# Sums of the adaLN modulation as rows through DRAM, weighings one tile later, and a first output tile in halves

## The edit

Each quarter's sum is taken by two products with one row of output (`total`), behind the first two tiles of the next quarter (behind two convolution blocks for the last). VectorE copies the row out, and it goes through DRAM: out as a row, back as columns, bias and gains on VectorE (`row_of`), out again, and back into all partitions with a broadcasting load. The diagonals, their products and copies are gone. The weighings stand one tile later in VectorE's order, and the tap loads stand ahead of the fifth weighing's load instead of the third's. The ring of banded matrices has 8 slots, not 10. ScalarE runs a small SiLU ahead of the wait for the convolution, and the first output tile's SiLU, copy and rest are done in two halves. Declarations of tiles and semaphores are left out below.

```diff
-MSLOTS = 10
+MSLOTS = 8
 # SyncE
+            def store_total(q, h):
+                sp.wait_ge(total_done, ONE + 2 * q + h + 1)
+                sp.dma_start(mod_raw[q:q + 1, 512 * h:512 * h + 512], total_row[0:1, h, :]).then_inc(raw_stored, 16)
+            def load_total(q):
+                sp.wait_ge(raw_stored, 32 * q + 32)
+                sp.dma_start(modc[:, q, :], mod_raw[q].rearrange("(p k) -> p k", k=KT)).then_inc(modc_loaded, 16)
+            def store_row(q):
+                sp.wait_ge(vcol_done, q + 1)
+                sp.dma_start(mod_rows[q].rearrange("(p k) -> p k", k=KT), vcol[:, q, :]).then_inc(rows_stored, 16)
                 for n in range(2 * KT):
                     if q == 0 and n == 2:
+                        load_x(3)
+                    if q == 0 and n == 4:
                         load_small()
+                    if q > 0 and n in (3, 5):
+                        store_total(q - 1, n // 2 - 1)
+                    if q > 0 and n == 8:
+                        load_total(q - 1)
+                    if q > 0 and n == 14:
+                        store_row(q - 1)
...
+            store_total(NQ - 1, 0)
+            store_total(NQ - 1, 1)
+            load_total(NQ - 1)
             sp.wait_ge(v_done, ONE + NQ * QB)
             sp.dma_start(bout_row[:, :], b_out[0:1, :].partition_broadcast(P)).then_inc(bout_loaded, 16)
+            def load_row(j):
+                sp.dma_start(rows[:, j, :], mod_rows[(0, 2, 1)[j]:(0, 2, 1)[j] + 1, :].partition_broadcast(P)
+                             ).then_inc(rows_loaded[j], 16)
 # GpSimd
-            def diagonal(j):
...
-                pool.tensor_tensor(diag[:, j], ident[:, :].unsqueeze(2).to_broadcast([P, P, KT]),
-                                   cc.unsqueeze(1).to_broadcast([P, P, KT]), ALU.mult).then_inc(diag_done, 1)
 # ScalarE
+            act.activation(gap_a[:, :], epsc[:, :], ACT.Silu)
+            def silu_first():
+                act.wait_ge(zt_done, 1)
+                for h in range(2):
+                    for k in range(4 * h, 4 * h + 4):
+                        last = act.activation(s_full[:, k, :], ps[:, PZ + h, P * (k % 4):P * (k % 4) + P], ACT.Silu,
+                                              bias=col[:, 6, k:k + 1], scale=col[:, 5, k:k + 1])
...
+                    hi = act.activation(s_hi[:, 0, 4 * h:4 * h + 4, :], s_full[:, 4 * h:4 * h + 4, :], ACT.Copy)
+                    hi.then_inc(sh_done if h == 1 else sh_first, 1)
-            silu_tile(0, 0)
-            for j in range(4):
-                act.wait_ge(brow_tr, j + 1)
-                dst = rows[:, j, :] if j < 3 else h2[:, 0, :]
-                b0 = (PH, PR)[j % 2]
-                act.activation(dst, ps[:, b0:b0 + 2, :].rearrange("p b n -> p (b n)"), ACT.Copy).then_inc(rows_done, 1)
+            silu_first()
 # VectorE
+            def summed_row(q, h):
+                if q > 0:
+                    dve.wait_ge(raw_stored, 32 * q + 16 * h - 16)
+                dve.wait_ge(acc_row, 2 * q + (ONE + h + 1))
+                dve.tensor_copy(total_row[0:1, h, :], ps[0:1, MODB, :]).then_inc(total_done, 1)
             for i in range(NT):
                 if i + 3 < NT:
                     gained(i + 3)
                 if i + 2 < NT:
                     h_lo(i + 2)
-                weigh(0, 2 * i)
-                weigh(0, 2 * i + 1)
                 evacuate(0, i)
                 if i >= 1:
                     gate(0, i - 1)
+                    weigh(0, 2 * i - 2)
+                    weigh(0, 2 * i - 1)
             for k in range(4):
                 split_lo(1, k)
             gate(0, NT - 1)
+            weigh(0, 2 * NT - 2)
+            weigh(0, 2 * NT - 1)
             for q in range(1, NQ):
                 p = q - 1
-                column(p)
                 for i in range(NT):
-                    weigh(q, 2 * i)
-                    weigh(q, 2 * i + 1)
+                    if i > 0:
+                        weigh(q, 2 * i - 2)
+                    if i > 1:
+                        weigh(q, 2 * i - 1)
...
                     evacuate(q, i)
+                    if i < 2:
+                        summed_row(p, i)
+                    if i == 1:
+                        weigh(q, 1)
+                    if i == 6:
+                        row_of(p)
...
             p = NQ - 1
-            column(p)
...
             convolved(p, 0)
+            summed_row(p, 0)
...
             convolved(p, 1)
+            summed_row(p, 1)
...
+            def s_low_first(h):
+                dve.wait_ge(sh_done if h == 1 else sh_first, 1)
+                dve.tensor_tensor(s_lo[:, 0, 4 * h:4 * h + 4, :], s_full[:, 4 * h:4 * h + 4, :],
+                                  s_hi[:, 0, 4 * h:4 * h + 4, :].bitcast(F32),
+                                  ALU.subtract).then_inc(sl_done if h == 1 else sl_first, 1)
 # TensorE
-            def columns(q):
-                pe.wait_ge(acc_done, 2 * KT * q + (ONE + 2 * KT))
-                pe.wait_ge(modc_done, ONE + q)
-                for j in range(KT):
-                    last = pe.matmul(ps[:, MODB, 16 + j:17 + j], acc[:, bass.ds(j, P, step=KT)], ones[:, 0:1],
-                                     start=(j == 0), stop=True, skip_group_check=True)
-                last.then_inc(acc_col, 1)
+            def total(q, h):
+                pe.wait_ge(acc_done, 2 * KT * q + (ONE + 2 * KT - 1 + h))
+                pe.wait_ge(total_done, ONE + 2 * q + h)
+                pe.matmul(ps[0:1, MODB, :], ones[:, 0:1], acc[:, 512 * h:512 * h + 512],
+                          start=True, stop=True).then_inc(acc_row, 1)
                 for i in range(NT):
                     project(q, i)
+                    if i < 2:
+                        total(q - 1, i)
...
             for b in range(QB):
                 conv(NQ - 1, b)
+                if b < 2:
+                    total(NQ - 1, b)
...
-            for j in range(4):
-                pe.wait_ge(diag_done, j + 1)
...
-                for h in range(2):
-                    last = pe.matmul(ps[:, b0 + h, :], ones[:, :],
-                                     diag[:, j, 64 * h:64 * h + 64, :].rearrange("p j k -> p (j k)"),
-                                     start=True, stop=True)
-                last.then_inc(brow_tr, 1)
```

More of the change, by code:

```diff
@@ L119, in dit_layer @@
         pre = seq("pre", [P, 2, 2 * CQ], F32)
+        total_row = seq("total_row", [1, 2, 512], F32)
         assert off[0] <= top[0]
@@ L136, in dit_layer @@
         rows = seq("rows", [P, 3, D], F32)
-        diag = at("diag", [P, 4, P, KT], F32, R1 + 16 * KB)
         junk2 = at("junk2", [P, D], F32, R2 + 12 * KB)
@@ L155, in dit_layer @@
         gap_p = small("gap_p", [P, 1])
+        gap_a = small("gap_a", [P, 1])
         ssx = small("ssx", [P, NT])
@@ L163, in dit_layer @@
         sx = small("sx", [P, 2, 3])
-        vcol = small("vcol", [P, 3, KT])
+        vcol = small("vcol", [P, 4, KT])
         rwt = small("rwt", [P, KT, NE])
@@ L244, in dit_layer @@
         first_rows = nc.dram_tensor("first_rows", [2, P], F32).ap()
-        g3_rows = nc.dram_tensor("g3_rows", [P, D], F32).ap()
+        mod_raw = nc.dram_tensor("mod_raw", [4, D], F32).ap()
+        mod_rows = nc.dram_tensor("mod_rows", [4, D], F32).ap()
         ps = ctx.enter_context(nc.psum_tensor("ps", [P, 8, 512], F32))
@@ L283, in dit_layer @@
         acc_done = sem("acc_done")
-        acc_col = sem("acc_col")
+        acc_row = sem("acc_row")
+        total_done = sem("total_done")
+        raw_stored = sem("raw_stored")
+        modc_loaded = sem("modc_loaded")
         modc_done = sem("modc_done")
@@ L297, in dit_layer @@
         vcol_done = sem("vcol_done")
[L298 to L301, removed]
+        rows_stored = sem("rows_stored")
+        rows_loaded = [sem(f"rows_loaded{j}") for j in range(3)]
         stats_done = sem("stats_done")
@@ L309, in dit_layer @@
         zt_done = sem("zt_done")
+        s_first = sem("s_first")
+        sh_first = sem("sh_first")
+        sl_first = sem("sl_first")
         s_done = sem("s_done")
@@ L458, in _ @@
             load_x(2)
-            load_x(3)
             def load_ada(q, n):
@@ L500, in _ @@
                              w_out_t[:, 4 + 2 * h:6 + 2 * h, :]).then_inc(stage_loaded[h], 16)
+            store_total(NQ - 1, 0)
+            store_total(NQ - 1, 1)
+            load_total(NQ - 1)
             sp.wait_ge(v_done, ONE + NQ * QB)
             sp.dma_start(bout_row[:, :], b_out[0:1, :].partition_broadcast(P)).then_inc(bout_loaded, 16)
+            sp.wait_ge(rows_stored, 16 * (NQ - 1))
+            def load_row(j):
+                sp.dma_start(rows[:, j, :], mod_rows[(0, 2, 1)[j]:(0, 2, 1)[j] + 1, :].partition_broadcast(P)
+                             ).then_inc(rows_loaded[j], 16)
+            load_row(0)
             h2_out = h2_rows.rearrange("(a i) d -> a i d", i=NT)
@@ L517, in _ @@
             load_xr(1, 1, True)
-            sp.wait_ge(rows_done, 4)
```

(74 more changed lines are left out.)

## The computation

```python
mod = jax.nn.silu(c) @ w_ada[i] + b_ada[i]
sh1, sc1, ga1, sh2, sc2, ga2 = [m[:, None, :] for m in jnp.split(mod, N_MOD, axis=-1)]
h = modulate(x, g_mix_pre[i], sh1, sc1)
# conv_module: in-projection, gate, 31-tap depthwise convolution, layer norm, SiLU, out-projection
a, gt = jnp.split(h @ w_in + b_in, 2, axis=-1)
u = a * jax.nn.sigmoid(gt)
u = depthwise_conv(u, w_dw, b_dw)
u = jax.nn.silu(layernorm(u, ln_g, ln_b))
y = u @ w_out + b_out
x = x + ga1 * rmsnorm(y, g_mix_post[i])
tokens = modulate(x, g_ffn_pre[i], sh2, sc2).reshape(B * S, D)
f = grouped_moe(tokens, router_w, router_b, exp_w_gate[i], exp_w_up[i], exp_w_down[i])
x = x + ga2 * rmsnorm(f[:B * S].reshape(B, S, D), g_ffn_post[i])
```

## Where the time went without the edit

| what | value |
|---|---|
| time, median of 3 runs | 1013.51 us (1010.92 to 1016.17) |
| the profiled execution's own time | 1011.22 us |
| its span in the profile | 1009.5 us |
| mean granted TensorE clock | 0.926 of full speed |
| TensorE matmul busy | 842.0 us, 83% |
| VectorE / ScalarE / GpSimd busy | 574.8 / 401.5 / 397.7 us |

### Profiler output for the unedited kernel

One profiled execution on the slowest core, in us unless ns is written; L12 is line 12 of the kernel. 1 busy time (PEld: TensorE's weight loads), 2 busy tenths in 40 slices (PEclk: granted clock), 3 DMA queues, 4 the chain that ended last, 5 costly groups with the idle time before them and its releaser, 6 DMA issues.

```text
span 1009.5 us, 14514 instructions
## 1 busy us (share of the span) xinstructions
PE 842.0 (83%) x4145; PEld 701.8 (70%) x4146; DVE 574.8 (57%) x648; ACT 401.5 (40%) x524; POOL 397.7 (39%) x362
## 2 busy tenths in 40 slices
PE   2399899999999799996348999999999999989500
PEld 0188789889889578885336787777778778767400
DVE  2769656345565735454665778474535534567257
ACT  1231202001103344552226777474544545557242
POOL 2047243243245422223024667364424433444336
PEclk9999899999999899998559999999999999999755
DMA  8762532434322112134817999886755555663193
GB/s 308 309 179 84 178 82 81 135 73 137 88 64 84 63 42 79 67 100 188 336 49 285 357 352 378 347 305 242 269 221 208 207 216 204 224 266 124 48 366 138
DMA packets 50009, 188.85 MB, mean 187 GB/s; under 512 B 15793, under 2 KB 16433, under 8 KB 33585
## 3 DMA queue, kind: packets, MB, share of 16 engines
q1 hardware_dynamic: 43570, 168.42, 45.9%
q0 software_dynamic: 6400, 19.93, 5.6%
HBM read 171.02 MB, written 20.45 MB: 190 GB/s over the span
## 4 chain that ended last, share of the span: by engine, by line
PE 66%; DVE 11%; issue 6%; POOL 6%; DMA 4%; ACT 3%; SPq 2%; POOLq 1%; ACTq 0%; DVEq 0%
PE ps L1775 6%; PE ps L1737 4%; PE ps L1739 4%; PE ps L1738 4%; PE ps L1932 4%; PE ps L1956 4%; PE ps L1937 3%; PE ps L1958 3%; PE ps L1934 3%; PE ps L1935 3%; PE ps L1933 3%; PE ps L1957 3%; PE ps L1936 3%; PE ps L1827 3%; PE ps L1829 3%
## 5 line engine op out<-in xcount | busy, mean ns | idle before, releaser
L1036 ACT ACTIVATE pr_hi<-raw_gu 128x1024 fp32r (+1 forms) x128 | 132.2, 1057 | 83.9 <-PE ps L1937 56.1
L664 POOL TENSOR_TENSOR mx<-taps,eye 128x640 f32<-128x640 f32 x64 | 98.5, 1561 | 142.0 <-PE ps L1775 141.8
L1422 DVE TENSOR_TENSOR pr_lo<-raw_gu,pr_hi 128x1024 fp32r<-128x1024 f32 x96 | 115.5, 1244 | 64.2 <-ACT pr_hi L1036 63.9
L756 POOL TENSOR_TENSOR pr_lo<-raw_gu,pr_hi 128x1024 fp32r<-128x1024 f32 x32 | 78.6, 2457 | 135.2 <-ACT pr_hi L1036 128.5
L1737 PE MATMUL ps<-wi_hi,sp_hi 128*128 128x512 f32 x256 | 105.1, 410 | 2.4 <-DVE sp_lo L1202 2.4
L1739 PE MATMUL ps<-wi_hi,sp_lo 128*128 128x512 f32 x256 | 101.7, 397 | 0.0
L1738 PE MATMUL ps<-wi_lo,sp_hi 128*128 128x512 f32 x256 | 101.6, 397 | 0.0
L1419 DVE TENSOR_TENSOR pr_lo<-raw_d,pr_hi 128x1024 fp32r<-128x1024 f32 x48 | 64.7, 1381 | 63.8 <-ACT pr_hi L1030 63.8
L1030 ACT ACTIVATE pr_hi<-raw_d 128x1024 fp32r (+1 forms) x64 | 66.3, 1058 | 60.1 <-PE ps L1937 58.2
L932 ACT ACTIVATE pre<-pre 128x256 f32<-128x256 f32 x32 | 13.3, 416 | 192.7 <-DVE pre L1255 192.7
L1956 PE MATMUL ps<-pr_hi,het_hi 128*128 128x512 f32 x176 | 72.8, 413 | 15.9 <-DVE pr_lo L1419 7.6
(11 more groups left out here) (227 smaller groups left out, 1717.0 us busy)
## 6 DMA issues: line engine op xcount, KB each, us to landing
raw_d<-in_w_down SPq DMA_DIRECT2D x32, 1024.0 KB, 7.0
raw_gu<-in_w_gate SPq DMA_DIRECT2D x32, 1024.0 KB, 5.4
raw_gu<-in_w_up SPq DMA_DIRECT2D x32, 1024.0 KB, 7.0
ada_stage<-in_w_ada SPq DMA_DIRECT2D x64, 256.0 KB, 2.7
stage<-in_w_in SPq DMA_DIRECT2D x8, 1024.0 KB, 5.8
y_all<-y_rows SPq DMA_DIRECT2D x8, 1024.0 KB, 11.7
ada_first<-in_w_ada SPq DMA_DIRECT2D x3, 2048.0 KB, 15.2
xv<-in_x SPq DMA_DIRECT2D x4, 1024.0 KB, 24.8
```

The costliest lines, as they stand in the source:

```text
L1036: act.activation(pr_hi[:, slot_, :].rearrange("p (g n) -> p g n", g=2), raw_gu[:, bass.ds(q, 1), :, k, :].rearrange("p o g n -> p (o g) n" ...
L1422: dve.tensor_tensor(pr_lo[:, slot_, :].rearrange("p (g n) -> p g n", g=2), raw_gu[:, bass.ds(q, 1), :, k, :].rearrange("p o g n -> p (o g) ...
```

## Expected

TensorE was taken as the limit from the first quarter to the convolution's end; savings of 0.5 + 3 + 3 + 3.3 at the quarter ends and 5.7 behind the convolution, 15.5 us, led to 998 us, range 990 to 1006.

## On the chip

The edit saved 1.7% of the run time.

The kernel after takes 995.66 us (median of 4 runs, 994.73 to 997.01) against 1012.56 us before (4 runs, 1010.92 to 1016.17): the ratio is 0.9829, with a 95% interval of 0.9804 to 0.9855. The prediction was 998 us, 990 to 1006. The profiled execution took 996.50 us, its span is 994.8 us.

The account below looks back on a forecast made before the run.

Parts of the forecast that it names:

- The four quarter ends: Ends of the in-projection's quarters on TensorE: gains of 0.5, 3, 3 and 3.3 us from replacing eight one-column products with two 512-wide ones.
- The new pair of sums: Two 512-wide products on TensorE per quarter: about 1.8 us a pair, since four such products take 3.67 us.
- The old sets of the last three ends: Eight one-column products, 3.69 us a set, plus slower convolution behind: saving 3, 3 and 3.3 us after paying the new pair.
- the first quarter's end: TensorE waits 3.7 us for the weighing; only 0.5 us credited, as VectorE may stall on the fifth weighing's load.
- Behind the convolution: From last convolution to first output product: about 8 us instead of 15.7, 7.7 less some 2 for low clock, 5.7 us.
- 2 us of low clock: First output products: some 2 us lost at the low clock, which the diagonals' products had raised before.
- The strongest rival: Late fifth load starves TensorE and one-row products lower the clock: 1016 us; no own chance, within 0.5% 0.09, slower 0.04.
- The rival's late load: First quarter: the late load for the fifth weighing starves TensorE for some 8 us.
- the trips through DRAM: Small DMAs of the modulation row: they have many microseconds to land; no cost counted.
- the ring of eight slots: Ring of banded matrices: with eight slots it should stay ahead of its user; no cost counted.
- The experts: Stage after the output products: shifts as a block together with the output tiles; no gain or loss counted.

## Afterwards

### Why the prediction was right, and where its steps missed

The time fell by 16.9 us, from 1012.56 to 995.66 us; 15.5 us had been forecast. Two profiled runs place 13.8 us of it: 8.1 us in the four quarters of the in-projection, up to the last convolution product, and 5.7 us between that and the last output product.

The main cause, that of the quarters, is that the modulation sums no longer load TensorE with spaced weights at the quarter ends. The old sums used every eighth float of the accumulator, 32 bytes apart, as weights: such a load took 335 ns against 192 ns for a packed one, a set of eight sums 3.69 us, and the granted clock fell from 2.4 to 1.2 GHz behind it. With eight such products put back at each quarter end of the kernel after it took 1015.8 us, 20 us more, of which 15.9 us lie in the quarters. With eight one-column products from packed weights it took 1004.3 us: 1.68 us a set, and no fall of the clock. Whether the clock falls for the spacing or for the length of such a set, 3.70 us against 1.68, stays open.

- The four quarter ends were forecast at 0.5 + 3 + 3 + 3.3 = 9.8 us and gave 8.1. The mechanism was right as far as the prediction told it, with the low clock as part of the price. Three sizes were off, and in part they cancel:
  - The new pair of sums was put at 1.8 us. It takes 1.90 us, and the transposes and the convolution behind it lose another 0.14 and 0.20 us (1.02 us against the usual 0.88, 2.43 against 2.23): 2.24 us a pair, 1.8 us more for four.
  - The old sets of the last three ends, with the clock behind them, were put at 4.8, 4.8 and 5.1 us (the 3, 3 and 3.3 us with a pair added), 14.7 us in all. Put back with spaced weights they cost the quarters 15.9 us, 1.2 us more; the first of the four falls into a wait of TensorE.
  - The first quarter gave 1.2 us, where 0.5 us and the pair, 2.3 us, had been counted: 1.1 us less.

  Together that is 15.9 - 9.0 + 1.2 = 8.1 us, an estimate, as it takes the price of the old sets from their return to the kernel after.
- The prediction spoke of the old sets as one-column products and had no word on how their weights lie. That is what made them slow, as the two kernels with products put back show. It didn't spoil the sum, because the durations were taken from the trace.
- At the first quarter's end the prediction credited only 0.5 us, because the tap loads now stand ahead of the fifth weighing's load. That is what happened: VectorE stood 4.3 us for this load, TensorE 6.1 us for the weight splits, and with the tap loads and four other small loads moved back ahead of the third weighing's load the kernel took 992.4 us, 3.3 us less.
- Behind the convolution 7.7 us less 2 us of low clock were forecast. The first output product came 8.3 us sooner behind the last convolution product (8.4 us against 16.7), its 24 products took 8.4 us instead of 5.9, and 5.7 us were left at the last output product. That this is the number forecast is in part luck, as a start 0.6 us better and a clock 0.5 us dearer than forecast cancel. By parts: the table load and the half pieces 3.5 us, shown by the kernel with both taken back (998.3 us); the normalisation free of GpSimd's diagonals 1.6 us, shown by the kernel with the diagonals back on GpSimd (999.1 us, one run; 2.44 us against 0.81), whose first output product came 2.7 us later in all; the rest is argued from the two traces: the transposes of the first tile took 1.5 us instead of 2.0, and before, the rest of the first tile was ready at 351.55 us and the first product started at 354.45, behind the diagonals' products. The low clock is shown as well: with unused products in TensorE's gaps the 24 products took 5.6 us, but the kernel took 996.1 us, no less than without them.
- The strongest rival had the one-row sums lower the clock as the old ones did. They did not: from 177.2 to 309.7 us the granted clock is 1.00, here the first of the two stretches (stretch, length, busy time of PE, PEld, DVE, ACT, POOL, granted clock, DMA share, GB/s):

```profile
177.20:242.80 65.60, 65.60 (x374) 55.60 (x373) 38.78 (x45) 9.76 (x16) 25.98 (x17) 1.00 0.38 107
```

From 109.6 to 177.2 us it is 0.97, but the low clock lies ahead of the first new sum, which starts at 117.04 us: it is 0.50 from 109.6 to 113 us, behind TensorE's wait of 6.1 us. The rival's late load did come, at the smaller price told above.
- That the trips through DRAM have time to land and that the ring of eight slots stays ahead held: TensorE's waits between 60 and 345 us name no banded matrix, and VectorE's between 100 and 520 us no load of a modulation row.
- The experts were taken to shift as a block. They did within the spread: from the last output to the last expert product 487.7 us before and 485.2 after, where kernels with the same expert code lie between 484.7 and 490.0. So the 3.1 of the 16.9 us that the traces don't place are within what two profiled runs can't tell. A part of the spread is one wait. In the last expert TensorE waits for VectorE's rests, before and after:

```profile
PE ps L1956 <- DVE pr_lo L1419: 7.6, 1, 7.6
```

```profile
PE ps L2012 <- DVE pr_lo L1484: 4.8, 1, 4.8
```

Its first product starts 4.5 us behind VectorE's start on the rests before (946.28 and 941.79) and 1.7 us after (932.35 and 930.61). In the kernel with one-column products from packed weights put back, 1004.3 us, it is 5.6 us, so it doesn't follow the new sums. What TensorE does in these microseconds no run shows.

### What to carry to other kernels

Look at the weight loads' own durations before you judge a small product: a sum over partitions with the matrix as weights pays for how that matrix lies in memory, and may cost the products behind it the clock as well, as it did here. When a load is moved behind others in one queue, count the issues ahead of it and ask who stands waiting for it; here twenty small issues, 12.4 us in all, cost 3.3 us of the whole. A tile that opens a stage is worth cutting in halves even if its first products run at the low clock: here the halves and the early table load brought the first output product 3.5 us forward, and the last one 3.6 us.

### What the runs showed of the hardware that was not expected

Spaced weights, 32 bytes apart in float32, load in 335 ns instead of 192 in the products put back, each of which runs in two passes, and eight of these at 2.4 GHz go by at 0.231 us a pass instead of 0.105. In transposes the same spacing shows in the load alone, 188 ns against 140, and the pace stays at 0.11 us. The spaced set doesn't gain from the fast clock: the first of the four sets of the kernel before ran at a granted clock of 0.50 and took 3.8 us (105.80 to 109.62), the others took 3.7 us at 1.00. The Trainium skill, "SBUF — State Buffer", section "Door 1: The DMA port swizzle", says that memory is read in lines of 16 bytes and that an access pattern which goes to a new line each time pays for it. By that rule the loads agree in direction, 335 ns against 192 here.

The clock falls although TensorE shows as busy without a gap: behind the spaced set the granted clock is 0.62 over 3.7 us, behind the packed one 1.00 over 2.3 us.
